# Naming ScalarE's activation table sets where the need changes, in a two-layer hybrid backbone

## The diff under test

At places in ScalarE's program where the kind of function changes, an instruction that loads a named table set is written. One of the sets holds logarithm and exponential together, one the sigmoid, one SiLU. No other engine's program is changed. Where SiLU follows the logarithm and exponential set in retention, and where the second layer's value gate needs a sigmoid, no set is named ahead of it; the set for the functions that follow is named behind it.

```diff
+            tables = nc.scalar.preload_act_table_set
+            LOG_EXP, SIGMOID, SILU = "natural_log_exp_and_others", "sigmoid_and_others", "silu_and_others"
...
             act(cond..., ACT.Silu).then_inc(act_cond.sem, act_cond.step(("cond silu",)))
             eng.wait_ge(act_cond.sem, act_cond.n)
+            tables(LOG_EXP)
...
                         act(wk(Y[YR] + 512 * c)[:, lo:N], dense.get("rg", l, c)[:, 0:w], ACT.Silu)...
+                        tables(LOG_EXP)
                         eng.wait_ge(act_ret.sem, act_ret.n)
                         weights_high(split_at["ret", l, c, 2] + HIGHS + 1)
...
                 last_mixed = [None]
+                tables(SIGMOID)
                 eng.wait_ge(pool_rwkv.sem, pool_rwkv.at("pads rwkv", l, -1))
...
                     low_rank(0)
                     low_rank(1)
+                    tables(LOG_EXP)
                     for d in range(2):
...
                                 act(wk(RW_SCR), big.get("vgate", l, c), ACT.Sigmoid, ...)
+                                tables(LOG_EXP)
                                 eng.wait_ge(act_rwkv.sem, act_rwkv.n)
...
                     rsqrt(act_rwkv, wk(RW_SCR + 1024)[:, lo:N], big.get("var", l, c)[:, 0:w], 1.0 / 64, "ln", ...)
+                    tables(SIGMOID)
...
                             act(K, K, ACT.Copy, scale=om)...
+                            if dd == 1:
+                                tables(SILU)
                             eng.wait_ge(act_hgrn.sem, act_hgrn.n)
...
                             act(wk(Y[YH] + 512 * h)[:, lo:N], ps[:, 0:w], ACT.Silu)...
+                            tables(SIGMOID if h < 3 else LOG_EXP)
                             eng.wait_ge(act_hgrn.sem, act_hgrn.n)
                         weights_high(split_at["hf", l, h, dd] + HIGHS + 1)
...
+                tables(SIGMOID)
                 t0, t1 = rspan(l)
...
                         if i == 3 * KT - 1:
+                            tables(LOG_EXP)
                             eng.dma_start(work[:, X:X + KT * N], xscr)...
```

## The program it belongs to

```python
y = xf * lax.rsqrt(jnp.mean(xf * xf, axis=-1, keepdims=True) + NORM_EPS)          # every norm
# RWKV-7
v = v + (v_first - v) * jax.nn.sigmoid(v0 + (h @ v_down) @ v_up)                  # second layer only
g = jax.nn.sigmoid(gd) @ g_up
kk = kk * lax.rsqrt(jnp.sum(kk * kk, axis=-1, keepdims=True) + L2_EPS)
w_raw = -jax.nn.softplus(-(w0[d] + jnp.tanh(wd) @ w_up[d])) - 0.5                 # then exp(-exp(w_raw))
a = jax.nn.sigmoid(a0[d] + ad @ a_up[d])
o = merge_heads((o - mean) * lax.rsqrt(var + RWKV_LN_EPS)) * lnx_w + lnx_b
# retention
return merge_heads(rms_norm(o)) * jax.nn.silu(g)
# HGRN2
forget = lb[d] + (1.0 - lb[d]) * jax.nn.sigmoid(f32f)
inp_gate = (1.0 - lb[d]) * jax.nn.sigmoid(-f32f)
return merge_heads(rms_norm(o, norm_w)) * jax.nn.silu(g)                          # its q: jax.nn.silu(q)
# merge
merged = gate_rw * (y_rw @ w0) + gate_ret * (y_ret @ w1) + gate_hg * (y_hg @ w2)  # gates: sigmoid(P)
```

## The kernel as it stood

| | before |
|---|---|
| median time | 2694.13 us (three runs, 2691.98 to 2695.18) |
| profiled execution: its time / its span | 2688.82 us / 2687.0 us |
| TensorE matmul, busy | 2337.4 us (87%) |
| VectorE, busy | 1339.3 us (50%) |
| ScalarE, busy | 1052.1 us (39%) |
| GpSimd, busy | 417.2 us (16%) |
| mean granted TensorE clock | 0.937 of full speed |
| share of the chain that ended last | TensorE 24%, VectorE 7%, ScalarE 5%, issue 2% |

### Profiler output for the unedited kernel

One profiled execution on the slowest core, in us unless ns is written; L12 is line 12 of the kernel. 1 busy time (PEld: TensorE's weight loads), 2 busy tenths in 40 slices (PEclk: granted clock), 3 DMA queues, 4 the chain that ended last, 5 costly groups with the idle time before them and its releaser, 6 DMA issues. The chain is left out here.

```text
span 2687.0 us, 55983 instructions
## 1 busy us (share of the span) xinstructions
PE 2337.4 (87%) x23978; PEld 1953.4 (73%) x23978; DVE 1339.3 (50%) x1931; ACT 1052.1 (39%) x1441; POOL 417.2 (16%) x395
## 2 busy tenths in 40 slices
PE   3688889898889899998999986798888988798998
PEld 1565767686867768876888865676876877787997
DVE  1534545546336543445444454465565545456665
ACT  2434333323245432234223345443244255445544
POOL 0001313122124310001000010131231235200000
PEclk6798999999999989998999988898998989898999
DMA  5331313131221122232222232200000021254553
GB/s 225 135 118 65 119 41 141 40 115 56 97 71 55 63 90 94 98 126 71 94 94 95 97 113 92 77 28 25 3 26 26 3 71 63 72 161 169 175 175 122
DMA packets 64471, 242.10 MB, mean 90 GB/s; under 512 B 7136, under 2 KB 8288, under 8 KB 62688
## 3 DMA queue, kind: packets, MB, share of 16 engines
q1 hardware_dynamic: 62064, 218.66, 23.9%
q10 hardware_dynamic: 2160, 19.85, 1.9%
HBM read 232.19 MB, written 6.29 MB: 89 GB/s over the span
## 5 line engine op out<-in xcount | busy, mean ns | idle before, releaser
L394 PE MATMUL psum<-normed_high,weights_high 128*128 128x512 f32 (+1 forms) x1592 | 592.7, 372 | 102.2 <-DVE weight_ring_parts L972 58.3
L395 PE MATMUL psum<-normed_low_part,weights_high 128*128 128x512 f32 (+1 forms) x1592 | 574.2, 361 | 0.0
L396 PE MATMUL psum<-normed_high,weight_ring_parts 128*128 128x512 f32 (+1 forms) x1592 | 572.8, 360 | 0.0
L972 DVE TENSOR_TENSOR weight_ring_parts<-weight_ring,weights_high 128x1024 fp32r<-128x1024 f32 (+1 forms) x327 | 418.0, 1278 | 237.3 <-ACT weights_high L1464 230.1
L394 PEld LDWEIGHTS psum<-normed_high,weights_high 128*128 128x128 f32 x1592 | 317.6, 200 | 183.8 <-DVE weight_ring_parts L972 71.9
L1464 ACT ACTIVATE weights_high<-weight_ring 128x1024 fp32r<-128x1024 f32 (+1 forms) x327 | 340.0, 1040 | 243.7 <-PE psum L396 158.2
L396 PEld LDWEIGHTS psum<-normed_high,weight_ring_parts 128*128 128x128 f32 x1592 | 316.5, 199 | 42.4
L395 PEld LDWEIGHTS psum<-normed_low_part,weights_high 128*128 128x128 f32 x1592 | 317.9, 200 | 39.4 <-issue 1.0
L449 PE MATMUL psum<-work 64*64 64x64 f32 (+1 forms) x9088 | 310.0, 223 | 27.0 <-issue 14.4
L449 PEld LDWEIGHTS psum<-work 64*64 64x64 f32 x9088 | 295.4, 135 | 39.3 <-issue 27.9
L1262 DVE TENSOR_TENSOR work<-work,psum 128x512 f32<-128x512 f32 x144 | 99.1, 688 | 155.5 <-PE psum L449 155.4
(11 more groups left out here) (231 smaller groups left out, 3578.3 us busy)
## 6 DMA issues: line engine op xcount, KB each, us to landing
weight_ring<-in_weights SPq DMA_DIRECT2D x407, 512.0 KB, 3.3
x_scratch<-work ACTq DMA_DIRECT2D x2, 2048.0 KB, 9.2
weight_ring<-in_weights SPq DMA_DIRECT2D x16, 256.0 KB, 2.7
work<-x_scratch ACTq DMA_DIRECT2D x2, 2048.0 KB, 8.2
work<-in_ret_constants ACTq DMA_DIRECT2D x2, 1152.0 KB, 13.7
work<-in_small_weights ACTq DMA_DIRECT2D x2, 1152.0 KB, 5.1
work<-in_x ACTq DMA_DIRECT2D x1, 2048.0 KB, 14.2
constants<-in_constants ACTq DMA_DIRECT2D x1, 1315.0 KB, 8.5
```

Of the source, the lines that this page charges most:

```text
L394: mm(ps, w[0][:, cols], x[0], start=first, stop=False)
L395: mm(ps, w[0][:, cols], x[1], start=False, stop=False)
L396: return mm(ps, w[1][:, cols], x[0], start=False, stop=last)
L972: tt(ring_r[:, i % RING, o], ring[:, i % RING, o], high[:, n % HIGHS, o].bitcast(F32), ALU.subtract).then_inc(vec_split.sem, vec_split.ste ...
```

## Measured

The kernel now needs 2.3% less time.

| | before | after |
|---|---|---|
| median time | 2693.06 us (four runs, 2690.2 to 2695.18) | 2630.13 us (four runs, 2628.24 to 2634.39) |
| ratio after to before | | 0.9769, 95% interval 0.9752 to 0.9786 |
| profiled execution: its time / its span | 2688.82 / 2687.0 us | 2634.39 / 2632.6 us |
| TensorE matmul, busy | 2337.4 us | 2328.3 us |
| ScalarE, busy / instructions | 1052.1 us / 1441 | 983.2 us / 1387 |

The kernel became 62.9 us faster by the medians. The two profiled executions lie only 54.4 us apart in span: the one of before was quicker than its four timed runs and the one of after was the slowest of its four.

A forecast was written before the change was run, and what follows sets the result against it. TensorE, busy 87% of the span, was taken as the bound, with gain only where it waits for ScalarE. Layer 1's 29 us plus layer 0's about 32 us made 61 us; less a fifth, about 49 us: 2645 us, between 2618 and 2672.

The forecast's parts named there:

- 23 removable loads: Mostly layer 1: of 26 chain loads, 23 leave (retention 4, RWKV 6+2, HGRN gates 2, roots 5, norms 4), 29 us.
- one norm more: Layer 0: the same loads leave the path as in layer 1, plus another norm's, about 32 us.
- the discount: Whole kernel: a fifth off 61 us, for next limits (weight conversions, VectorE) and added loads delaying conversions and copies; leaves about 49 us.
- The way to a slower kernel: Loads behind retention SiLUs, HGRN switches, value gates delay conversions, 36 us and more; roots hidden, lower clock; about 2710 us, chance 0.03.
- the 61 us before the discount: Both layers' path loads: 29 us in layer 1 and about 32 us in layer 0.
- The prediction's first sentence: Whole kernel: TensorE is busy 87% of the span, so gain comes only where it stands still for ScalarE.
- the load ahead of the decay exponential: RWKV tile, line 1659: third load on the path stays, its new place between sigmoid and exponential having no idle time.

## Afterwards

### Why the prediction was right in direction and mostly in mechanism, and where its size was off

**The main cause.** The kernel was 62.9 us faster, and 52.0 us of that come from the shared table set for logarithm and exponential: with that set named and the sigmoid and SiLU loads back at their first use, the kernel took 2640.95 us instead of 2692.99. It takes the two loads of 1.283 us out of each of 37 reciprocal roots. At most of these they stood behind the wait for TensorE's sum, inside a latency that the other engines then waited for: TensorE's idle time (span less busy time) fell from 349.6 to 307.8 us. Naming the other sets early, in idle time, is the smaller part: alone it brought 11.2 us (2681.75 against 2692.99). Within the intervals the two add up to the whole.

**The counts.** The prediction said that 118 loads become about 64 and that ScalarE loses 69 us of work. The trace has 64, and 68.9 us. That these 69 us are not what the time fell by, although the two numbers are near, shows in the key root of RWKV: with its sixteen loads put back ScalarE worked 20.1 us more and the kernel took 2631.94 us instead of 2630.13, because ScalarE had idle time behind that root, 4.57 us at one tile, which took up both loads. The prediction said of every root that its loads come after the wait for the sum; for these eight that does not hold, but it counted none of them on the path either. With the same sixteen loads at the root that ends an RWKV tile, TensorE stood still 11 us longer in the two RWKV stages, and the kernel took 2637.94 us. What counts is which loads stand on the path.

**The loads on the path.** The prediction counted 23 removable loads on the chain of work that ended last, which covers the last 38% of the time, 29 us, and assumed the same and one norm more for the first layer: 61 us. Of these, 10 loads (12.8 us) were loads of the sigmoid that move into idle time, and the rest, 48 us, loads of the roots. The runs gave 11.2 us and 52.0 us, so by the medians the sizes of the two parts held. The mechanism, loads taken out of a path that TensorE waits for, is shown for the larger part. With the early names alone TensorE's idle time fell by only 1.5 us in the trace, from 349.6 to 348.1 us; the other 8.4 us of the shorter span are TensorE busy time, which the prediction did not expect to move. How the early names bring their 11.2 us is thus not shown.

By stage the count was less exact. The lead of the kernel after is how much earlier than the kernel before it starts the same VectorE instruction. In layer 1 it grew by 5.8 us in retention up to the first mixing of RWKV (5.1 counted) and by 18.8 us from there through HGRN2 into the merge (15 loads, 19.2 us, counted). In layer 0 retention gave more, 7.9 us against 5.1, and RWKV and HGRN2 together less, 10.7 us against 19.2. For that shortfall two reasons are seen in the traces. In the first RWKV tile of layer 0 the lead fell from 12.3 to 6.6 us. Over this stretch TensorE was granted 0.94 of its clock, where it had 1.00 before, and was busy 72.8 us instead of 68.3 us. A part of the stretch in the kernel before (length, busy us by engine, granted clock third from the end):

```profile
321.08:354.78 33.70, 30.49 (x821) 26.55 (x819) 12.09 (x20) 7.34 (x12) 5.45 (x5) 1.00 0.35 127
```

The same part in the kernel after:

```profile
312.08:348.21 36.13, 32.41 (x826) 28.62 (x824) 12.09 (x19) 7.70 (x12) 5.09 (x4) 0.94 0.31 119
```

VectorE's busy time is equal, TensorE's is 1.9 us longer. This loss is not tied to the change of the roots: the kernel with the early names alone, whose roots are as before, also lost 4.6 us against the kernel before over the same instructions, and the kernel in which 28 of the added loads stood behind the conversions or copies that follow them, whose instructions here are those of the kernel after, lost 1.0 us. The other reason: the last HGRN2 roots of layer 0 are hidden in part, as TensorE starts the gate projections beside them. TensorE's timeline of the kernel after:

```profile
920.98 2.08 PE L817 MATMUL psum<-work,constants 128*128 128x512 f32 x2 [4.57 <-POOL work L1972]
923.43 2.08 PE L817 MATMUL psum<-work,constants 128*128 128x512 f32 x2 [0.37 <-POOL work L1972]
924.51 1.42 PE L394 MATMUL psum<-normed_high,weights_high 128*128 128x512 f32 x1
```

The gates begin at 924.51 us, while VectorE takes up the last root only at 927.05. In the kernel before they began at 946.28, so TensorE's lead is 21.8 us there, where VectorE's lead behind the last root reads 24.3 us. The extra lead is gone three projections later (21.1 us).

**The step that failed: the discount.** The prediction took a fifth, 12 us, off its 61 us, for limits that a released path meets next and for the added loads that stand ahead of weight conversions and would delay them, and so said 49 us and 2645 us. The medians give 62.9 us (by the interval 58 to 67 us), which leaves no room for it. The first effect exists in a single stage, the hidden HGRN2 roots above. The second, the delayed conversions, is not shown beyond about 1 us: with the added loads moved behind the conversions, layer 1's HGRN2 stage took 158.8 and 159.1 us instead of 164.5 us, but TensorE stood still only 1.0 to 1.1 us less in it, the rest being its busy time at a granted clock of 0.92 instead of 0.89, and layer 0's HGRN2 stage did not get shorter. In the whole kernel the delay is not resolved: with HGRN2's sixteen loads moved it took 2627.79 us, with all 28 moved 2623.69 us, against 2630.13 us, and the intervals overlap. The way to a slower kernel, which put the same 28 loads at 36 us, is thereby ruled out: moving them brought 6.4 us by the medians. That the 61 us before the discount lie so near the 62.9 us is partly luck: in the two traces laid side by side the gain is 54.4 us, with retention above the count and layer 0's RWKV and HGRN2 below it. Which terms of the 61 us were larger than counted stays open in part, as these traces end 8.5 us less apart than the medians and their stages do not add up to the measured gain. The prediction's first sentence, that the gain can only come where TensorE stands still, holds for 45 of these 54.4 us; the other 9.1 us are shorter TensorE busy time.

**What the early names could do.** The prediction said that the load ahead of the decay exponential would stay, since its new place has no idle time, and it does: it starts 0.02 us behind the last sigmoid and the exponential follows at once.

**A rule that a page states.** The Trainium skill, on the page "ScalarE: Activation LUTs", section "What ACT_TABLE_LOAD costs", gives 1283 ns for the load and about 1380 ns of drain for every switch to a different set. The trace agrees with the 1283 ns. It shows no such drain here: in the kernel after, a sigmoid ends at 621.19, the load starts at 621.21 and the exponential at 622.50, a switch of 1.31 us. The measurement decides, and it is the 1.28 us by which the prediction priced each load.

On the same page of the Trainium skill, the section "Table sets: the hidden batching unit" says that one set holds both exponential and logarithm, so that the pair needs one load. The trace agrees: in the kernel after no load stands between the two functions of any root. The automatic placement in the kernel before had not made use of it at any of its 37 roots.

### What to carry to other kernels

Look for table loads that start right behind a wait: each such load is latency on whatever waits for that function, while one in an idle stretch is free. Name a set that holds both functions of a pair, and name it at the place where ScalarE is idle anyhow. Count the loads on the path by place, not the engine's busy time: sixteen loads at one root cost nothing that the runs resolve here, and the same two loads at another held VectorE up by 2.0 to 2.6 us more each time.

### What the runs showed of the hardware that was not expected

A stage in which nothing was changed differs between traces by more than some of the effects under study. Layer 0's RWKV stage, whose instructions are the same in the kernel after and in the two kernels whose added loads were moved behind conversions in other stages, took 491.83, 483.05 and 493.23 us, at a granted TensorE clock of 0.97, 0.98 and 0.97; TensorE was busy for 440.72, 435.82 and 441.95 us of it. A difference of a few microseconds between two traces is therefore read from the stage in which something was changed, and there from TensorE's idle time apart from its busy time.

A load of the set that is already loaded is not skipped: the sixteen redundant loads put back at the key root of RWKV each took 1283 ns.
